# The order of the compares that choose the width of an expert's block

### What does this kernel compute?

```python
def moe_swiglu(h, w_router, b_router, w1, w3, w2):
    logits = h.astype(jnp.float32) @ w_router.astype(jnp.float32) + b_router.astype(jnp.float32)
    top_v, top_i = lax.top_k(logits, TOP_K)              # TOP_K = 2
    gates = jax.nn.softmax(top_v, axis=-1)
    comb = jnp.sum(jax.nn.one_hot(top_i, N_EXPERTS, dtype=jnp.float32) * gates[..., None], axis=-2)
    ...
    for e in range(N_EXPERTS):                           # 8 experts, 1024 -> 1408 -> 1024
        y = y + comb[..., e:e + 1] * swiglu(h, w1[e], w3[e], w2[e])
    return y
```

### What was edited?

All compares of an expert stand ahead of its first block. The widest bound is compared first (is the count below 209?); if so, the next narrower bound follows directly behind, and so on down to 145, behind which lies the block of 144 columns. The first compare that does not hold jumps to the block of the width above it. The blocks follow in the order 144, 160, 176, 208, 256, as before, without compares between them; what a block does, the branch at its end and its hint stay as they are.

```diff
             def by_width(e, c, widths):
 
-                n, here = widths[0], f"expert{e}_of_{widths[0]}"
+                n = widths[-1]
                 if len(widths) == 1:
                     expert(e, n, c)
                     return
-                pe.br_lt(c, n + 1, on_true=here, on_false=f"expert{e}_over_{n}")
-                with nc.body(here, valid_engines=[pe.engine]):
+                m = widths[-2]
+                pe.br_lt(c, m + 1, on_true=f"expert{e}_to_{m}", on_false=f"expert{e}_of_{n}")
+                with nc.body(f"expert{e}_to_{m}", valid_engines=[pe.engine]):
+                    by_width(e, c, widths[:-1])
+                with nc.body(f"expert{e}_of_{n}", valid_engines=[pe.engine]):
                     expert(e, n, c)
-                with nc.body(f"expert{e}_over_{n}", valid_engines=[pe.engine]):
-                    by_width(e, c, widths[1:])
```

### Where does the old version spend its time?

How to read it: one execution, slowest core, us unless ns; L and a number is a source line. 1 busy time by engine, 2 the same in 40 slices (tenths; PEclk the granted TensorE clock), 3 DMA queues, 4 the chain that set the end, 5 groups by cost and what they waited for, 6 DMA issues and landing times.

```text
span 1730.9 us, 26002 instructions
## 1 busy us (share of the span) xinstructions
PE 1488.1 (86%) x11320; PEld 1425.0 (82%) x11320; DVE 600.9 (35%) x815; ACT 461.0 (27%) x646; POOL 398.0 (23%) x288
## 2 busy tenths in 40 slices
PE   5777794797999999998968784999999986999992
PEld 4555694697999999997957682999999986999992
DVE  6757598734102111014696622011110110010115
ACT  6767421433222122222313312111111110010114
POOL 1101571253344333443450512000000000000005
PEclk9999897899999999998988897999999997999995
DMA  9999231113423323233221027589789792658644
GB/s 319 326 308 348 67 98 32 41 59 118 126 74 100 108 74 98 58 101 98 74 73 49 6 71 271 193 272 334 242 286 318 271 309 76 216 164 300 228 146 169
DMA packets 249973, 286.70 MB, mean 166 GB/s; under 512 B 7469, under 2 KB 241599, under 8 KB 249814
## 3 DMA queue, kind: packets, MB, share of 16 engines
q1 hardware_dynamic: 244886, 272.17, 48.4%
q0 software_dynamic: 3760, 12.09, 1.9%
q10 hardware_dynamic: 1200, 0.56, 0.1%
HBM read 266.45 MB, written 19.07 MB: 165 GB/s over the span
## 4 chain that ended last, share of the span: by engine, by line
PE 71%; DVE 15%; DMA 5%; issue 4%; SPq 2%; ACT 2%; POOL 1%; POOLq 0%; DVEq 0%; ACTq 0%
PE PP L746 29%; PE PP L1014 21%; PE PP L1026 11%; DVE work L1499 7%; DMA mem<-in_w_ada 4%; PE PP L759 2%; PE PP L791 2%; DVE stat L1595 2%; PE PP L720 1%; PE PP L731 1%; PE PP L985 1%; PE PP L996 1%; DVE stat L1428 1%; DVE mem L1441 1%; DVE mem_r L1437 1%
## 5 line engine op out<-in xcount | busy, mean ns | idle before, releaser
L746 PE MATMUL PP<-hT_r,mem_r 128*128 128x260 f32 x2624 | 428.5, 284 | 4.6 <-DVE xT L1453 3.2
L1014 PE MATMUL PP<-big,mem 128*128 128x144 f32 (+2 forms) x2816 | 372.9, 295 | 22.8 <-issue 22.0
L1014 PEld LDWEIGHTS PP<-big,mem 128*128 128x128 f32 x2816 | 370.7, 191 | 23.5 <-issue 22.4
L604 POOL TENSOR_TENSOR mem_r<-mem,mem_r 128x1024 fp32r<-128x1024 f32 (+1 forms) x108 | 279.0, 2598 | 407.7 <-ACT mem_r L1141 407.0
L746 PEld LDWEIGHTS PP<-hT_r,mem_r 128*128 128x128 f32 x2624 | 362.5, 189 | 6.5 <-issue 2.5
L746 PE MATMUL PP<-mem_r 128*128 128x260 f32 x1312 | 263.8, 283 | 0.0
L746 PEld LDWEIGHTS PP<-mem_r 128*128 128x128 f32 x1312 | 201.7, 188 | 0.0
L1026 PE MATMUL PP<-big,mem 128*128 128x144 f32 (+2 forms) x1408 | 193.5, 294 | 0.0
L1026 PEld LDWEIGHTS PP<-big,mem 128*128 128x128 f32 x1408 | 186.6, 190 | 0.0
L1689 DVE TENSOR_TENSOR big<-PP,stat 128x256 f32<-128x256 f32 x88 | 37.4, 425 | 394.4 <-ACT stat L1324 394.4
L702 POOL DMA_INDIRECT mem<-y_by_expert,place x10 | 9.9, 986 | 624.5 <-SPq L534 621.8
(11 more groups left out here) (236 smaller groups left out, 1100.5 us busy)
## 6 DMA issues: line engine op xcount, KB each, us to landing
mem<-in_w_moe SPq DMA_DIRECT2D x48, 1536.0 KB, 8.8
mem<-in_w_ada SPq DMA_DIRECT2D x48, 1024.0 KB, 11.2
mem<-in_w_moe SPq DMA_DIRECT2D x32, 1408.0 KB, 9.4
mem<-in_w_dense SPq DMA_DIRECT2D x20, 1024.0 KB, 5.5
mem<-in_w_in SPq DMA_DIRECT2D x16, 1024.0 KB, 5.4
mem<-in_w_moe SPq DMA_DIRECT2D x16, 1024.0 KB, 6.8
mem<-in_w_dense SPq DMA_DIRECT2D x16, 704.0 KB, 4.7
mem<-in_w_out SPq DMA_DIRECT2D x8, 1024.0 KB, 5.1
```

Of the source, the lines that this page charges most:

```text
L604: pool.tensor_tensor(r_(raw), raw, read_(hi), ALU.subtract).then_inc(w_lo, 1)
L746: mm = pe.matmul(PP[q][:, h, 0:HT], r_(w[:, k, :]), r_(x[:, k, HT * h:HT * h + HT]), start=(i == 0 and w is wh and x is hi), stop=(i == le ...
L1014: mm = pe.matmul(PP[w][:, f % 2, 0:n], raw[:, w, k, :], hn[:, k, 0:n], start=(k == 0), stop=(k == KD - 1))
```

### How fast was the old version?

| | before |
|---|---|
| device time, median of 3 runs (lowest to highest) | 1734.02 us (1733.95 to 1735.37) |
| the profiled execution's own time | 1732.69 us |
| its span in the trace | 1730.9 us |
| TensorE busy, share of the span | 1488.1 us, 86% |
| TensorE's share of the chain that ended last | 71% |
| "issue" in that chain | 4% |
| granted TensorE clock, mean | 0.941 |

### What was expected?

TensorE was taken to set the end of the experts' stage. Jumps -16.0, faster first matmuls -1.7 and added compares +0.3 gave -17.4 us, so 1716.6 us, range 1713.5 to 1723.0, with 0.90 for faster.

### Did it help?

The kernel needs nearly the same time, 0.38% less.

| | before | after |
|---|---|---|
| device time, median (lowest to highest), six runs each | 1734.69 us (1733.48 to 1737.46) | 1728.47 us (1725.49 to 1730.72) |
| ratio, 95% interval | | 0.9962 (0.9950 to 0.9975) |
| the profiled execution's own time | 1732.69 us | 1730.72 us |
| its span | 1730.9 us | 1728.9 us |
| "issue" in the chain that ended last | 4% | 3% |

The kernel became faster by some 6.6 us (0.0038 of 1734.69), where 17.4 us were forecast.

What follows compares the result with a forecast made beforehand.

Steps and rivals of the forecast that it cites:

- Two of three jumps go: Before the expert of 208 columns: one of three jumps over blocks not taken is left, a gain of 16.0 us.
- What is left idle before the expert of 208: TensorE's idle time there falls from 19.54 to 2.43 us, or to 4.6 us if all three jumps cost alike.
- No cost for the experts of 144 columns: In the six experts of 144 columns, the added compares fall through and stay hidden behind queued matmuls.
- 1.7 us back from the clock: The first 64 matmuls behind the long idle time, 13.27 us against 11.3 later, give back some 1.7 us more.
- Added compares: Compares that fall through: hidden in the experts of 144 columns, an estimated 0.3 us in sight in the other two.
- The path to a slower kernel that was named: Each compare falling through costs some 2 us: 4 us before five experts of 144, 6 before 160; about 1743 us; slower 0.07.

### Why was the prediction right in its direction and wrong in its size?

**The main cause of the measured outcome.** The change removed two jumps of 4.95 and 4.94 us before the expert of 208 columns, but 9.28 us of the 19.54 us idle there stayed, as a late branch and a dear first jump in them were not touched. And the three compares more that now stand ahead of the block of 144 columns moved its code, so that the branch at the end of expert 3's block, with its hint, came to take 4.29 instead of 0.32 us. That put 2.74 us of idle time and a stretch of lower clock before expert 4. Some 6.6 us were left of the gain. With the code of experts 1 to 7 shifted by 208 instructions that never run, and no work added, every branch at a block's end took 0.30 to 0.34 us, and the new kernel's ratio to the old one was 0.9943 (0.9926 to 0.9960) instead of 0.9962 (0.9950 to 0.9975), 3.3 us of 1734.69; the intervals overlap, the times (1722.21 to 1724.21 against 1725.49 to 1730.72 us, not in one comparison) do not. With three instructions put into the old kernel ahead of the experts, this branch took 4.10 us there too, and the kernel 0.18% more time.

**Two of three jumps go: right.** The forecast was that one jump is left for the wide experts. The records show it: one compare of 8.00 us before the expert of 208 instead of 7.62, 4.95 and 4.94, and one of 4.87 instead of 4.78 before that of 160.

**What is left idle before the expert of 208: wrong, the largest miss.** The forecast read 19.54 us as three jumps, equal among themselves or like the one before the expert of 160, and left about 3.5 us (between 2.43 and 4.6). 9.28 us were left. 19.54 us held a fourth part, the branch at the end of the block before (3.76 us, where the other seven take 0.31 to 0.36), and the first jump was dearer than the others. Both belong to the part that the change keeps. The records of the branches in the trace before show all four; the forecast divided the idle time instead of reading them. The branch and the jump were again 3.14 and 8.00 us after. With the new kernel's code shifted by 208 instructions that never run, the branch was in time, the jump took 4.59 us and 3.05 us were left idle, within what the forecast gave for one jump; a second wait of 3.15 us came behind the first five matmuls there.

**Why the jump is dear behind a late branch: its fetch starts late.** Eight kernels were traced: the old and the new one, three with hints moved, one shifted by three instructions and two by 208. The first jump before the expert of 208 took 7.3 to 8.0 us in the six of them in which the branch in front of it was late, 4.59 and 5.14 us in the two in which it was not. In the six, the first fetch of code inside the jump starts 3.1 to 3.8 us after the jump's start; in the other jumps it starts within 1.0 us, but for one of 6.59 us with no late branch in front, in which it starts after 2.3 us. From that fetch to the jump's end all 24 took 4.05 to 4.49 us. Why the fetch starts late is open: that it waits for a fetch made shortly before is argued from this, and the shift by 208 instructions moved the jump's target too. A block of weights that held it up at every such boundary is not borne out by the 4.59 us.

**No cost for the experts of 144 columns: wrong for one of six.** Experts 1, 2, 3 and 7 show no idle time after the change, as forecast, but expert 4 shows 2.74 us. From the last transposes of the expert before to the 288 matmuls that follow the first 64, TensorE needed 8.28 us before (1354.09 to 1362.37) and 12.93 us after (1354.49 to 1367.42): 4.65 us given back. The forecast had taken the code to stay as it was apart from the compares; that three instructions move all of a block's code, and that its last branch can come late for it, was not in it.

**1.7 us back from the clock: wrong.** The forecast took back what the 64 first matmuls behind the long idle time need more than later ones, less what they need more behind a short one (13.27 less 11.29 less 0.20, which is 1.78 and not 1.7). The stretch at 1.2 GHz (half the granted clock) behind the long idle time fell from 20.5 to 10.2 us, but it had lain mostly in idle time, with 3.60 us of matmuls in it, and then held 6.10 us. The 64 first matmuls of the expert of 208 took 14.52 instead of 13.27 us. Two new stretches of 3.4 us at the lower level came behind 2.74 and 2.73 us of idle time; the 64 first matmuls of the expert of 160 took 10.30 instead of 8.93 us. In two traces of the new kernel with hints moved, which took 1726.29 and 1726.09 us against the 1730.72 of the trace after, the clock did not fall before the expert of 160 (8.93 us behind 2.21 and 2.44 us of idle time), and the 64 first matmuls of the expert of 208 took 12.91 and 13.34 us. That is 2.6 to 3.0 us of the 4.4 to 4.6 between them, so the clock is a likely part of the spread of 5 us between runs of the new kernel.

**Added compares: right.** 65 ns each where they fall through; the four ahead of expert 4 start within 0.4 us (1356.9 to 1357.3), some 0.13 us apart. The 0.3 us that were put in sight stood on no row; the idle time before the expert of 160, with two more compares on its path, grew by 0.30 us (2.43 to 2.73). The path to a slower kernel that was named, that each compare breaks the flow of instructions by some 2 us, is refuted by the same record. (By its own terms, three such breaks less 2.86 us hidden show 3.1 us before each of five experts, where about 4 were put.) The Trainium skill, page "Advanced Engine Details and Errata", section "Control Flow Timing", gives about 108 ns for a compare and branch. The 65 ns recorded here lie below that, the 0.13 us from one start to the next above it.

The sum, in the profiled pair: from the last transposes before the expert of 208 to its 288 matmuls 33.24 us before (1422.28 to 1455.52) and 24.24 after (1427.33 to 1451.57), so 9.0 gained where 17.7 were forecast; 4.65 lost before expert 4 and 1.67 before the expert of 160 (11.80 to 13.47 us), where 0.3 in all was forecast; 0.7 lost elsewhere. That is 2.0 us, in the slowest of six executions after; the medians of all runs show the 6.6.

### What carries over to other kernels?

Where the trace records branches, read each one's own time before dividing an idle time among them: a branch over blocks of code costs some 5 us here, but 7.3 to 8.0 with a late one in front of it, and only the jumps that a change removes count. A change in a program with large blocks and hinted branches moves all code behind it; compare the branches at every block's end in both traces, and try the new kernel with some instructions that never run ahead of the blocks, which add no work: with them no block's end was late here, and the ratio was 0.9943 instead of 0.9962, with intervals that overlap. Put an expert's compares together ahead of its blocks, so that the common case falls through them and any other costs one jump: four that fall through start within 0.4 us, while the cheapest jump took 4.35 us.

### What did the runs show of the hardware?

- A hint did not help a branch that stood in certain places of the code. Modulo 256 instructions, from an arbitrary zero, branches at 6 to 198 took 0.30 to 0.36 us and those at 201 to 237 took 2.92 to 4.29 us. In one expert the edge lies between 198 and 201; moving the hint by one output block made no difference on either side of it. Why it is so was not found.
- A late branch ended 2.48 to 2.56 us after the start of the one 16.4 KB fetch of code inside it (ten of them), a jump over blocks 4.05 to 4.49 us after the start of the first of its two (24 of them). What made one dearer than another was when that fetch started.
- A second wait can come a few matmuls behind a jump: 3.15 us after five matmuls in the new kernel with its code shifted by 208 instructions, 0.67 us in the old one shifted alike, and none in the six other kernels.
- Idle times of 2.63 and 2.64 us before the expert of 160, in the old and the new kernel shifted by 208 instructions, were followed by 64 matmuls of 8.93 and of 10.44 us: the clock was granted at 0.50 for 3.4 us behind the second and did not fall behind the first. Before expert 4 it fell behind idle times of 2.18 to 2.74 us in all four traces that have one, so the length of the idle time alone did not decide it.
